# A four-layer hybrid backbone on eight cores: activations laid out channels by tokens by the host

## The edit

- The host hands x over as channels by tokens and takes y back so. x is loaded straight into `x_fm`, in eight transfers of two channel chunks by 512 tokens; `x_tile`, `y_tile` and their copies are gone. GpSimd's queue starts its weights when two of these transfers have landed (before: four of tokens).
- The first mean square of layer 0 is ahead of the modulation on TensorE. Layer 0's first four modulation groups are computed, added to their bias and used in eight half groups (shift and scale of the same channels in turn), and after each quarter VectorE forms two chunks of normalised x.
- The final norm is formed as in the layers: mean square over partitions into all columns, root on ScalarE, then `final` on VectorE (x times gain times root, in place), one chunk at a time, each stored by its own transfer of 256 KB.
- The pooling's projection stands in three places in the scan: two, three and three.

```diff
-    x_in = din("x", [T, D])
+    x_in = din("x", [D, T])
-    y_out = dout("y", [T, D])
+    y_out = dout("y", [D, T])
...
-                                 (6, [("su", 7)], [("d", 6)]), (7, [("d", 7)], [("ya", t) for t in range(4)])):
+                                 (6, [("su", 7)], [("d", 6)]), (7, [("d", 7)], [("ya", 0), ("ya", 1)]),
+                                 (8, [("ya", 2), ("ya", 3), ("ya", 4)], [("ya", 5), ("ya", 6), ("ya", 7)])):
...
-        for t in range(4, NT):
-            FILL[8][0].append(("ya", t))
...
+        ADA0 = [(w + k // 2, k % 2) for k in range(4) for w in (0, 2)]
...
@@ TensorE
-            for i in range(8):
-                x_tile(i)
+            q.wait_ge(d_one.pre(0))
+            mean_square(0, 0, 0)
             q.wait_ge(a_sc.pre(0))
-            for ng in range(4):
-                ada(0, ng)
+            for k, (ng, p) in enumerate(ADA0):
+                ps = tile(("ada0", ng, p), d_mod0.pre(k))
+                wv, ld = weight("ada", 0, ng, p)
+                q.wait_ge(ld)
+                for n in range(2):
+                    for kc in range(KC):
+                        m = mm(ps[:, n:n + 1], wv[:, kc, n * 128:(n + 1) * 128], scond[:, kc:kc + 1], kc == 0, kc == KC - 1)
+                m.then_inc(p_ada0.sem, 1)
             for l in range(depth):
                 if l == 0:
                     q.wait_ge(d_init.pre(0))
-                    mean_square(0, 0, 0)
                 k_first(l)
-                if l == 0:
-                    for i in range(8, 16):
-                        x_tile(i)
-                else:
+                if l:
                     mean_square(l, 0, 1)
                 proj_fm(l, "q", ("q", l), p_q, range(4))
                 if l == 0:
                     mean_square(0, 0, 1)
...
                     if i == 13:
-                        if l + 1 < depth:
-                            mean_square(l + 1, 0, 0)
-                        else:
-                            mean_square_by_tokens(0)
-                    if i > 13 and l == depth - 1:
-                        for k in range(8) if i == 14 else range(8, 12):
-                            y_tile(k)
+                        mean_square(l + 1, 0, 0)
...
-            mean_square_by_tokens(1)
-            for i in range(12, 16):
-                y_tile(i)
+            mean_square(depth, 0, 1)
@@ VectorE
-            for ng in range(4):
-                ada(0, ng)
-            ada_AB(0, 0, d_mod.pre(3))
+            for k in range(4):
+                for n in (2 * k, 2 * k + 1):
+                    ng, p = ADA0[n]
+                    piece = ng * 4 + p * 2
+                    q.wait_ge(p_ada0.pre(n))
+                    tt(modfm[:, 0, piece:piece + 2], bank("ada0", ng, p)[:, 0:2], bada[:, 0, piece:piece + 2], ALU.add).then_inc(d_mod0.sem, 1)
+                q.wait_ge(d_mod0.pre(2 * k + 1))
+                stt(AB[:, 0, 0, 2 * k:2 * k + 2], modfm[:, 0, 8 + 2 * k:10 + 2 * k], 1.0, gn[:, 0, 0, 2 * k:2 * k + 2],
+                    ALU.add, ALU.mult).then_inc(d_AB.sem, 1)
+                norm(0, 0, 0, 2 * k)
+                norm(0, 0, 0, 2 * k + 1)
...
+                def final(h, c):
+                    q.wait_ge(a_rs.at(depth, h))
+                    q.wait_ge(d_xf.at(l, 15 if h else 11))
+                    stt(x_fm[:, c, half(h)], x_fm[:, c, half(h)], gfin[:, c:c + 1], rs_t[h], ALU.mult, ALU.mult).then_inc(d_fin.sem, 1)
...
-                if l + 1 < depth:
-                    for c in range(KC):
+                for c in range(KC):
+                    if l + 1 < depth:
                         norm(l + 1, 0, 0, c)
-                        if c == 3:
-                            x_ff(13)
-                else:
-                    x_ff(13)
-                    y_copies(0)
+                    else:
+                        final(0, c)
+                    if c == 3:
+                        x_ff(13)
                 x_ff(14)
                 x_ff(15)
-            y_copies(8)
+            for c in range(KC):
+                final(1, c)
@@ GpSimd
-            for t in range(4):
+            for t in range(2):
                 q.wait_ge(x_ld[t].pre(0))
             load_to(("ada", 0, 3, 1))
@@ SyncE
-            for t in range(NT):
+            x_view = x_in.rearrange("(c p) t -> p c t", p=128)
+            for t in range(8):
                 if t == 4:
                     for p in range(2):
                         q.wait_ge(LOADS[NUM["ada", 0, 3, p]][3])
-                s_.dma_start(out=x_tm[t], in_=x_in[tok(t), :]).then_inc(x_ld[t].sem, 16)
+                h, cs = t // 4, slice(t % 4 * 2, t % 4 * 2 + 2)
+                s_.dma_start(out=x_fm[:, cs, half(h)], in_=x_view[:, cs, half(h)]).then_inc(x_ld[t].sem, 16)
...
-            for t in range(NT):
-                for cg in range(2):
-                    q.wait_ge(ev_tail(YT.index((t, cg))))
-                s_.dma_start(out=y_out[tok(t), :], in_=y_tm[t]).then_inc(y_st.sem, 16)
-            q.wait_ge(y_st.pre(7))
+            for h in range(2):
+                for c in range(KC):
+                    q.wait_ge(d_fin.pre(h * 8 + c))
+                    s_.dma_start(out=y_out[c * 128:(c + 1) * 128, half(h)], in_=x_fm[:, c, half(h)]).then_inc(y_st.sem, 16)
+            q.wait_ge(y_st.pre(15))
```

More of the change, by code:

```diff
@@ L220, in build_program @@
         hss = sb("hss", [128, NT, 4])
-        rsd = sb("rsd", [128, NT])
-        gdiag = [(bsgu_rep[:].rearrange("p g q -> p (g q)"), gml_rep[:])[c // 4][:, c % 4 * 128:c % 4 * 128 + 128] for c in range(8)]
         xn_t = [C[:].rearrange("p g e -> p (g e)")[:, i * 512:(i + 1) * 512] for i in range(2)]
@@ L244, in build_program @@
         merged = arena[:, 5 * 4096:7 * 4096].rearrange("p (c t) -> p c t", c=8)
-        x_tm = [arena[:, i * 2048:(i + 1) * 2048].bitcast(F32) for i in range(NT)]
-        u_flat = u_fm[:].rearrange("p c t -> p (c t)")
-        y_tm = [u_flat[:, i * 2048:(i + 1) * 2048].bitcast(F32) for i in range(4)] + x_tm[0:4]
         hff_lo = arena[:, 0:4 * 4096].rearrange("p (c t) -> p c t", c=16)
@@ L308, in build_program @@
         y_st = sig("y_st", step=16)
-        p_x = sig("p_x")
-        p_ada = sig("p_ada")
+        p_ada, p_ada0 = sig("p_ada"), sig("p_ada0")
         p_sq = sig("p_sq", per=4)
@@ L320, in build_program @@
         p_ff1, p_ff2 = sig("p_ff1", per=64), sig("p_ff2", per=22)
[L321 to L327, removed]
+        d_one, d_init = sig("d_one"), sig("d_init")
+        d_ev = sig("d_ev", per=len(D_EV), head=0)
+        d_mod, d_mod0 = sig("d_mod"), sig("d_mod0")
+        d_AB = sig("d_AB", per=2, head=4)
         d_xn = sig("d_xn", per=32)
@@ L349, in build_program @@
         a_sc = sig("a_sc")
-        a_ev = sig("a_ev", per=len(A_EV), head=4)
-        a_x1 = sig("a_x1")
+        a_ev = sig("a_ev", per=len(A_EV), head=0)
         a_sq = sig("a_sq", per=32)
@@ L369, in ev @@
             return d_ev.at(l, D_EV.index((stage, i))) if (stage, i) in D_EV else a_ev.at(l, A_EV.index((stage, i)))
[L372 to L378, removed]
         def h_idx(s):
@@ L465, in assign_ada @@
             assign(("ada", l, ng), ("ada", l, ng, 0), ("ada", l, ng, 1))
-        for i in range(8):
-            assign(("x", i))
-        for ng in range(4):
-            assign_ada(0, ng)
+        assign(("ms", 0, 0, 0))
+        ADA0 = [(w + k // 2, k % 2) for k in range(4) for w in (0, 2)]
+        for ng, p in ADA0:
+            assign(("ada0", ng, p), ("ada", 0, ng, p))
         for l in range(depth):
-            if l == 0:
-                assign(("ms", 0, 0, 0))
             for i in range(4):
                 assign_unit(l, "kf", i)
-            if l == 0:
-                for i in range(8, 16):
-                    assign(("x", i))
-            else:
+            if l:
                 assign(("ms", l, 0, 1))
@@ L531, in build_program @@
                     assign(("ms", l + 1, 0, 0))
-                if i > 13 and l == depth - 1:
-                    for k in range(8) if i == 14 else range(8, 12):
-                        assign(("y", k))
                 assign(("ff2", l, i), *(("ff2", l, kg, 1, i % 4 // 2) for kg in range(4)))
@@ L538, in build_program @@
         assign(("ms", depth, 0, 1))
-        for i in range(12, 16):
-            assign(("y", i))
         def bank(*key):
@@ L557, in block_of @@
             if name == "ada":
-                return w_ada[l, rest[0] * 2 + p], KC, p_ada.pre(ADA_N[l, rest[0]])
+                return w_ada[l, rest[0] * 2 + p], KC, p_ada.pre(ADA_N[l, rest[0]]) if l or rest[0] > 3 else p_ada0.pre(ADA0.index((rest[0], p)))
             if name == "pool":
@@ L627, in mean_square @@
                     m = mm(ps, ones_mean_bf[:], sq_t[c], c == 0, c == KC - 1)
-                m.then_inc(p_sq.sem, 1)
-            def mean_square_by_tokens(h):
-                ps = tile(("ms", depth, 0, h), a_ln.at(depth, h))
-                for c in range(KC):
-                    q.wait_ge(a_sq.at(depth, h * 8 + c))
-                for t in range(4):
```

(42 more changed lines are left out.)

## The program it belongs to

```python
mod = (silu(cond) @ w_ada + b_ada)                       # 6 x 1024
sh1, sc1, gt1, sh2, sc2, gt2 = split(mod, 6)
u = rmsnorm(x, g_norm1) * (1 + sc1) + sh1
proj = u @ w_in                                          # 6672 columns
y_a = pool_branch(xp, w_pool, pool_scale, grid)          # windows 2, 4, 8, 16
y_b = sgu_branch(su, sv, ...)
y_c, C, n, m = mlstm_branch(q, k, v, o_pre, gates, ...)  # two scans over chunks
merged = sum over r of sigmoid(br_pre[r]) * (y[r] @ w_branch[r])
x = x + gt1 * (merged @ w_out)
u2 = rmsnorm(x, g_norm2) * (1 + sc2) + sh2
x = x + gt2 * (square(relu(u2 @ w_ff1)) @ w_ff2)
```

## Baseline

| | before |
|---|---|
| time, median of 3 runs | 2201.18 us (2199.36 to 2201.43) |
| the profiled execution's time | 2199.79 us |
| its span, slowest core (core 1) | 2198.3 us |
| spans of the eight cores | 2189.6 to 2198.3 us |
| granted TensorE clock, mean over the span | 0.989 to 0.992 |
| TensorE busy | 2116.1 us (96%) |
| VectorE busy | 994.9 us (45%) |
| ScalarE busy | 754.1 us (34%) |
| TensorE in the chain that ended last | 80% |
| TensorE's wait for modulation weights | 22.9 us |
| TensorE's wait for u written by ScalarE | 11.5 us |

### Its profile

The page is one execution under the profiler, slowest core; times in us unless marked ns, Lnnn a source line. Parts: engine busy times, 40 slices in busy tenths (PEclk is TensorE's granted clock), DMA queues, the critical chain, the costliest instruction groups (busy, mean ns, idle before and its releaser), DMA issues.

```text
span 2198.3 us, 35915 instructions; the slowest of 8 cores (2189.6 to 2198.3 us)
## 1 busy us (share of the span) xinstructions
PE 2116.1 (96%) x12500; PEld 1040.7 (47%) x12500; DVE 994.9 (45%) x2028; ACT 754.1 (34%) x1511; POOL 219.9 (10%) x420
## 2 busy tenths in 40 slices
PE   3999999999999999999999999999999999999998
PEld 2554444444455444444445544444444544444445
DVE  1387755221248785421136767532023877642111
ACT  2445425320235432531043442443013444253102
POOL 1001110111101000011100100011110100000100
PEclk7999999999999999999999999999999999999999
DMA  9638794888535644589724844468972383445611
GB/s 169 132 115 156 120 170 76 139 150 152 93 68 131 120 85 88 88 155 154 133 52 97 173 86 81 85 116 142 148 128 50 119 151 69 73 69 86 97 32 77
DMA packets 74797, 243.16 MB, mean 111 GB/s; under 512 B 10112, under 2 KB 11648, under 8 KB 74624
## 3 DMA queue, kind: packets, MB, share of 16 engines
q0 software_dynamic: 59904, 213.02, 55.7%
q1 hardware_dynamic: 14720, 27.85, 4.0%
HBM read 422.31 MB, written 12.65 MB: 198 GB/s over the span
## 4 chain that ended last, share of the span: by engine, by line
PE 80%; DVE 8%; issue 5%; DMA 4%; ACT 2%; DVEq 0%; POOL 0%; SPq 0%; ACTq 0%; POOLq 0%
PE psum L613 80%; DVE s_C L1194 2%; DMA s_arena<-x 1%; DMA s_wslot<-w_in 1%; DMA s_wslot<-w_ada 1%; DVE s_ftiles L1194 1%; DVE s_p0t L1194 1%; DVE s_arena L1201 1%; ACT s_u_fm L943 1%; DVE s_C L1197 1%; DVE s_vw_ext L1194 0%; DVE s_arena L1197 0%; DVEq L93 0%; ACT s_arena L943 0%; ACT s_Cd_bf L943 0%
## 5 line engine op out<-in xcount | busy, mean ns | idle before, releaser
L613 PE MATMUL psum<-s_u_fm,s_wslot 128*128 128x512 bf16 x4352 | 987.7, 379 | 18.7 <-ACT s_u_fm L943 11.5
L613 PEld LDWEIGHTS psum<-s_u_fm,s_wslot 128*128 128x128 bf16 x4352 | 417.9, 98 | 502.5 <-issue 29.7
L613 PE MATMUL psum<-s_arena,s_wslot 128*128 128x512 bf16 x2048 | 480.7, 379 | 0.0
L613 PEld LDWEIGHTS psum<-s_arena,s_wslot 128*128 128x128 bf16 x2048 | 199.4, 98 | 238.1 <-issue 1.9
L1197 DVE SCALAR_TENSOR_TENSOR s_x_fm<-psum,s_modfm,s_x_fm 128x512 f32<-128x512 f32 x128 | 95.2, 749 | 421.8 <-PE psum L613 421.8
L943 ACT ACTIVATE s_ftiles<-psum 128x512 f32<-128x512 f32 x224 | 133.7, 597 | 377.3 <-PE psum L613 375.0
L943 ACT ACTIVATE s_tmpb<-psum 128x512 bf16<-128x512 f32 x256 | 151.7, 596 | 270.1 <-PE psum L613 269.4
L613 PE MATMUL psum<-s_wslot,s_u_fm 128*128 128x512 bf16 x1024 | 232.8, 379 | 0.0
L943 ACT ACTIVATE s_ftiles<-s_x_fm 128x512 bf16<-128x512 f32 x108 | 63.5, 621 | 302.7 <-DVE s_x_fm L1197 302.7
L613 PEld LDWEIGHTS psum<-s_wslot,s_u_fm 128*128 128x128 bf16 x1024 | 98.2, 98 | 108.3
L943 ACT ACTIVATE s_arena<-psum 128x512 bf16<-128x512 f32 x144 | 83.7, 593 | 185.1 <-PE psum L613 184.9
(11 more groups left out here) (140 smaller groups left out, 1706.9 us busy)
## 6 DMA issues: line engine op xcount, KB each, us to landing
s_wslot<-w_in POOLq DMA_DIRECT2D x104, 512.0 KB, 8.2
s_wslot<-w_ff POOLq DMA_DIRECT2D x104, 512.0 KB, 6.9
s_wslot<-w_ada POOLq DMA_DIRECT2D x96, 512.0 KB, 9.8
s_wslot<-poolm POOLq DMA_DIRECT2D x36, 512.0 KB, 4.9
s_wslot<-w_branch POOLq DMA_DIRECT2D x24, 512.0 KB, 9.1
s_arena<-w_ff POOLq DMA_DIRECT2D x24, 512.0 KB, 13.8
c_out<-s_Cout SPq DMA_DIRECT2D x32, 258.0 KB, 7.3
s_wslot<-w_out POOLq DMA_DIRECT2D x16, 512.0 KB, 5.5
```

Of the source, the lines that this page charges most:

```text
L613: return t_.matmul(out, lhsT=lhsT, rhs=rhs, start=start, stop=stop)
```

## Expected

TensorE, 96% busy, was taken to bound the kernel. Head 9 us, tail 10 us and pooling projection 1 us gave 2201 - 20 = 2181 us, between 2173 and 2190; faster by over 0.2%: 0.93, within 0.2%: 0.05, slower: 0.02.

## Timing with the edit

Change in run time: -0.44%.

The changed kernel took 2188.99 us (median of 20 runs; lowest 2186.16 us), the kernel before 2201.18 us (median of 20 runs). The ratio is 0.9956, with a 95% interval of 0.994 to 0.9973: faster, by about half of what was forecast (by the ratio 9.7 us, by the medians 12.2 us, where 20 us were forecast). The ratio is formed from the undisturbed runs of both kernels, and so differs a little from that of the medians.

The account below looks back on a forecast made before the run.

Parts of the forecast that it names:

- head: Start of the kernel: q following k at once takes off about 8 us, other terms added; 9 us less in all.
- ending: Kernel's end: about 12 us of closing transposes leave TensorE, wider mean square and longer last chain cost 1 us each; 10 us less.
- the danger: Both ends: late second-half u and smaller transfer rows eat all 20 us and cost 5 more, 2206 us; slower given 0.02.
- The quarters: Layer 0's modulation in the head: u comes forward; 2 us together with the earlier start of the weight queue.
- The clock at k's start: Head: mean squares leave their place ahead of k, so TensorE may enter k at a lower clock; 1 us lost.
- The scan's filling: Scan: the pooling projection in three places may save 1 us over four layers.

## Afterwards

### Why the prediction was half right

Forecast: 2181 us, 20 us less, from a head 9 us and an ending 10 us shorter and 1 us in the scan. Measured: 2188.99 us, a ratio of 0.9956, which is the ending's 10 us alone; the head gave nothing. That the time still lies inside the stated range (2173 to 2190 us) is no support for the head.

**The ending was right.** Its step was: the closing transposes leave TensorE's full stream (about 12 us), the mean square over all columns gives 1 us back, and behind the last product the new chain is 1 us longer. The last layer became 10.1 us shorter where 11 us were forecast (498.56 to 488.43 us, mean of the cores), and from the last update of x to the end it is 12.92 before and 13.07 us after (12.33 to 12.52 us in the three other kernels with the new ending), so that the forecast loss of 1 us did not show: the eight multiplications took 5.39 us where 6 us were put. That the sum is met so closely is in part luck, as two errors of 1 us cancel. With the new ending alone in the kernel before, the ratio was 0.9958, that of the whole change: this is the measured gain.

**The head was wrong, and this is what was missing.** The step that failed is: "After the change q follows k at once, while x is still landing. That takes off about 8 us." The first half of it came true: k and q, the first two projections of layer 0, are done at 67.7 us, over 9 us earlier (core 5). But the sum has no term for a later landing of x, and so leaves it where it was, at 68 us. It landed at 75.45 us, though it was asked for earlier, so the mean square of the second half, and v, the next projection, behind it, waited 1.8 and 4.9 us, and after the wait TensorE ran the v matmuls at its lower clock (granted 0.50; 8.89 instead of 7.07 us). At the gate projection the head had gained nothing (94.28 us before, 94.55 us after).

**The main cause is the length of x's rows.** Laid out by channels, a half of 512 float32 tokens has rows of 2 KB where a token's row had 4 KB. While x and the weights are both on their way, the two queues move the same number of packets (246 and 241 in 8 us before, 303 and 303 now; a packet of x holds about one row), so that halving x's packets cut its bytes in those 8 us from 0.86 to 0.58 MB and gave the weights 1.10 instead of 0.91 MB. It is shown from both sides: the changed kernel with x in rows of 4 KB, in memory and in SBUF, and nothing else altered, took 2179.73 us (ratio 0.9909) and reached the gate projection 10.4 us earlier; the kernel before with the second half of x in rows of 2 KB took 2212.82 us (ratio 1.0054) and reached it 10.5 us later (there 2.7 of the 10.1 us by which x landed later are later requests). The rival, that weights asked for earlier by half groups crowded x out, fell: with whole groups again x landed as late, and the kernel took 2190.04 us.

The prediction named the danger ("second-half u comes late, because squares now wait for the last piece of x, and smaller transfer rows slow both ends") and gave it almost no weight: 0.07 for every outcome that is not over 0.2% faster. It could have been priced: the trace of before shows x and weights side by side with 241 and 246 packets in 8 us, so that rows half as long would get a smaller part if these numbers stay equal. With 4 KB rows, which bring x's landing back (ScalarE's last squares, which wait for it, start at 65.48 us on core 5, where x had landed at 68.07 us before the change), the sum comes out: 2179.73 us, with a head 10.2 us shorter than before where 9 us was forecast. That too is in part luck: layer 0 was 2.0 us longer and the scan's 1 us did not come.

**The quarters** were given 2 us together with the weight queue's earlier start; the queue did start 3.0 us earlier (11.07 instead of 14.07 us on core 5), and k's second block of weights came 2.8 us earlier (51.70 instead of 54.48 us). The quarters themselves earned nothing: k waited for that block (4.07 us) long after u was ready, and with whole groups in their place it waited too (2.83 us) and the gate projection started no later (94.34 against 94.55 us).

**The clock at k's start** was given 1 us lost. The 62 matmuls of k and q took 16.14 us on core 5, where they had taken 8.21 and 7.07 us, so 0.9 us more; the granted clock reads 1.00 over this stretch, so that the rows do not show the clock as the reason.

**The scan's filling** was given 1 us and earned nothing. From the first of the pooling's matmuls to the first matmul behind the sequence, core 5 needs 180.79 - 171.21 = 9.58 us before and 181.53 - 171.93 = 9.60 us after; one wait for ScalarE took the other's place (in layer 0, in the mean of the cores, those for its copies into the arena fell from 1.5 to 1.0 us, those for Cd_bf rose from 1.3 to 1.9 us). Timelines of TensorE, before and then after:

```profile
171.21 0.59 PE L613 MATMUL psum<-s_p0t,s_wpool 128*128 128x512 bf16 x2
...
180.56 0.40 PE L613 MATMUL psum<-s_Cd_bf,s_arena 128*128 128x129 bf16 x4 [1.35 <-ACT s_Cd_bf L943]
180.79 1.89 PE L613 MATMUL psum<-s_u_fm,s_wslot 128*128 128x512 bf16 x8
```

```profile
171.93 0.59 PE L583 MATMUL psum<-s_p0t,s_wpool 128*128 128x512 bf16 x2
...
181.29 0.40 PE L583 MATMUL psum<-s_Cd_bf,s_arena 128*128 128x129 bf16 x4 [1.36 <-ACT s_Cd_bf L879]
181.53 1.89 PE L583 MATMUL psum<-s_u_fm,s_wslot 128*128 128x512 bf16 x8
```

**Left open:** the rest of layer 0 is 1.8 us longer in the changed kernel (533.08 to 534.87 us). All eight cores now wait for layer weights between 250 and 320 us, 0.2 to 3.2 us each, where three did before; in the means this is 1.5 against 0.7 us. That is not the whole of it: with the new ending alone in the kernel before these waits were 1.4 us in the mean, and layer 0 took 533.82 us. The three kernels with the new head and the new places in the scan have 534.87 to 535.37 us, the three without them 533.08 to 533.82 us; which of the two costs it was not tried.

### What to carry to other kernels

A transfer that shares its time with another queue was priced here by its packets, not only by its bytes: before a layout is changed, compare the row length of both streams, and give the stream that is waited for the longer rows (here two channel chunks by 512 tokens side by side, 4 KB). When work that stood ahead of a landing is removed, the landing becomes the end of the chain, and what moves it must be priced first. Taking passes out of a stretch where TensorE never waits paid almost in full (about 12 us of transposes, less about 1 us for the wider mean square, for 10.1 us of time).

### What the hardware showed that was not expected

With both queues loaded, the software queue (GpSimd's, with the weights) and the hardware queue (SyncE's, with x) moved the same number of packets in each of the four kernels shown (246 and 241, 303 and 303, 247 and 248, 282 and 286 in 8 us on core 5; within 3% on every core), whatever the size of x's packets; 2 KB rows in place of 4 KB made 2 MB of x take some 10 us longer to land, counted from the last request (32.36 instead of 22.32 us on core 5), while the two queues together moved only 5% less (1.68 against 1.77 MB).
